# A merge stage whose matmul chains over 512 columns are made as two chains over 256

## The chip, the core and the metric

The kernel runs on one core of a Trainium2 chip. The time is what the device needs for one execution, in microseconds. TensorE (PE) multiplies, VectorE (DVE), ScalarE (ACT) and GpSimd (POOL) do the rest, and SyncE (SP) issues most of the transfers. The kernel before took 2490.46 us, the median of 2 runs (2488.08 to 2492.84).

## The reference

One decoder layer over 2048 tokens of width 1024. The part that the change touches is the merge of four branches with gates that come from the same normalised input:

```python
ys = jnp.stack([ya, yb, yc, yd], axis=2)                      # 4 branches, 256 wide
branch = jnp.einsum('bskw,kwd->bskd', ys, branch_w)           # each to 1024
gates = jax.nn.sigmoid(xn @ merge_gate_w + merge_gate_b).reshape(b, s, 4, d)
merged = jnp.sum(gates * branch, axis=2)
return merged @ w_out
```

Ahead of it stands the projection of the input and the four branches themselves, behind it a router and a layer of 32 experts of which each token takes two, and a last normalisation.

## The kernel before

The whole program is one core's, written engine by engine with semaphores by hand. It has three stages one behind the other: the branches (to about 457 us of the span), the merge with its output projection and the router (to about 1571 us), and the experts.

In the merge the tokens are taken in TRIPS = 4 chunks of TM = 512. A chunk has UNITS = 32 units, one for each of 8 blocks of 128 output channels (d) and 4 branches (k). A unit makes two products with 512 token columns on the moving side and 128 channels as weights:

- the gate chain, over KD = 8 tiles of the input width, into `gbank` (two PSUM banks by turns);
- the branch chain, over 2 tiles of the branch's width, into `bbank` (two other banks by turns).

All operands are float32 split in two parts, high and low, of the type float32r, and each product of tiles is three matmuls: high by high, low activations by high weights, high activations by low weights. So a gate chain is 24 matmuls and a branch chain 6. A PSUM bank holds 128 x 512 float32, which is the whole output of a chain. `unit` (line 1559) waits and calls `product` (line 1552) twice. Unit 0's gate chain alone is made by `first_product` (line 1542), which the change leaves as it is. In the profile the weights are `w_hi` and `w_lo`, the input's parts `xn_hi` and `xn_lo`, the branches' `ys_hi` and `ys_lo`, and the banks `mrgps`.

Around it, for each unit: SP loads the unit's weights (640 KB, four units ahead); ACT writes `w_hi` (line 1449) and DVE `w_lo` (line 1676) for the next unit; ACT makes the tanh of the gate from `gbank` (line 1476) once the gate chain is full; DVE multiplies it with `bbank` (line 1693) once the branch chain is full, and adds it to the sum over the branches (line 1696). PE waits for the split weights (`w_split`), for the gate bank (`gate_free`) and for the branch bank (`prod_free`) of two units before. After the 32 units of a chunk, `project` (line 1577) multiplies the merged rows with `w_out`, also with matmuls of 512 columns.

Of the kernel before, what the change touches and what calls it, by code (L numbers as in the profile page):

```python
# [1256 lines left out]
def merge_branches(nc, io, dram, logits, done_sems, x_hi, x_lo, w_raw, w_in, act_raw):  # L1257


    TM = 512  # L1260
# [10 lines left out]
    with ExitStack() as ctx:  # L1271
        def sb(name, shape, dt=F32):
            return ctx.enter_context(nc.sbuf_tensor(name, shape, dt))
# [11 lines left out]
        w_hi, w_lo = sb("w_hi", [P, 2, WK, P], F32R), sb("w_lo", [P, 2, WK, P], F32R)  # L1285
# [255 lines left out]
        def _(pe):  # L1541
# [8 lines left out]
                return last  # L1550

            def product(bank, u, w_tiles, tiles):
                for kk, (hi, lo) in zip(w_tiles, tiles):
                    for j, (w, x) in enumerate(((w_hi, hi), (w_hi, lo), (w_lo, hi))):
                        last = pe.matmul(bank[:], w[:, u % 2, kk], x, start=(kk == w_tiles[0] and j == 0),  # L1555
                                         stop=(kk == w_tiles[-1] and j == 2))
                return last

            def unit(m, i):
                u = m * UNITS + i  # L1560
                k = i % NBR
                x_tiles = [(x_hi[:, a], x_lo[:, a]) for a in range(KD)]
                if u:
                    pe.wait_ge(w_split, u + 1)
                if u >= 2:
                    pe.wait_ge(g_free, u - 1)
                if m and i == 0:
                    for c in range(2):
                        pe.wait_ge(xp_in[c], 32 * m)
                (product(gbank[u % 2], u, range(KD), x_tiles) if u else first_product(gbank[0], x_tiles)).then_inc(g_full, 1)  # L1570
                if i in (0, 2):
                    pe.wait_ge(act_split, PIECES * m + i // 2 + 1)
                if u >= 2:
                    pe.wait_ge(b_free, u - 1)
                product(bbank[u % 2], u, range(KD, WK), [(ys_hi[:, a], ys_lo[:, a]) for a in (2 * k, 2 * k + 1)]).then_inc(b_full, 1)
# [983 lines left out]
```

## Time and profile before

| | before |
|---|---|
| median of the runs | 2490.46 us |
| span of the profiled execution | 2490.9 us |
| PE busy | 2344.6 us |
| DVE busy | 1374.7 us |
| ACT busy | 1107.2 us |
| mean granted clock of PE | 0.973 |

The span is that of one execution, taken by the profiler from its first to its last instruction. "Busy" is the time in which an engine had at least one instruction under way. PE has two rows: PE for matmuls, PEld for the weight load that each matmul needs. A matmul's record is longer than the distance to the next one's start, since they are pipelined; where a line of the timeline merges n like instructions, that distance is the merged length less one record's, over n - 1. A granted clock of 1.00 is 2.4 GHz, 0.50 is 1.2 GHz.

### The profile page before, as it was taken

The numbers are of one execution on the slowest core, as the hardware profiler recorded it, in microseconds if no ns is written. First come the engines' busy times: TensorE is split into PE (matmuls) and PEld (weight loads), VectorE is DVE, ScalarE is ACT, GpSimd is POOL, SyncE is SP. The second block draws the span as 40 slices with busy tenths as digits, with TensorE's granted clock in tenths as the row PEclk, the third lists the DMA queues.
The fourth block names the chain that finished last, engine by engine and source line by source line (L and its number), as shares of the span: only waits on it lengthen the run. The fifth ranks groups of instructions, "written<-read, shape, count | busy, mean of one in ns | idle before, by whom it ended". The sixth has DMA issues, their size and how long they took to land. (4 is left out here: it accounts for less than half of the span.)

```text
span 2490.9 us, 33940 instructions
## 1 busy us (share of the span) xinstructions
PE 2344.6 (94%) x11340; PEld 1842.1 (74%) x11341; DVE 1374.7 (55%) x2038; ACT 1107.2 (44%) x1410; POOL 675.7 (27%) x516
## 2 busy tenths in 40 slices
PE   6999989999999999999999999499999999999991
PEld 5777768788888888888888887377667776677771
DVE  7697767644443444444443444656555655557565
ACT  4534333233333333333333332367556665567663
POOL 3831101100000000000000000277555756558771
PEclk9999999999999999999999999699999999999995
DMA  7964846443463335433453323398778888789987
GB/s 216 354 245 161 317 155 203 125 129 96 131 215 126 99 114 188 151 120 95 152 192 93 95 85 126 137 336 318 269 260 290 300 293 288 261 306 365 326 289 287
DMA packets 314109, 517.42 MB, mean 208 GB/s; under 512 B 35420, under 2 KB 213856, under 8 KB 297632
## 3 DMA queue, kind: packets, MB, share of 16 engines
q1 hardware_dynamic: 297520, 458.44, 52.4%
q0 software_dynamic: 16496, 57.74, 9.3%
q8 instruction: 59, 0.97, 0.2%
q14 instruction: 34, 0.28, 0.0%
HBM read 431.17 MB, written 84.94 MB: 207 GB/s over the span
## 5 line engine op out<-in xcount | busy, mean ns | idle before, releaser
L1555 PE MATMUL mrgps<-xn_hi,w_hi 128*128 128x512 f32 x1016 | 397.0, 391 | 0.0
L1555 PE MATMUL mrgps<-xn_lo,w_hi 128*128 128x512 f32 x1016 | 395.4, 389 | 0.0
L1555 PE MATMUL mrgps<-xn_hi,w_lo 128*128 128x512 f32 x1016 | 395.4, 389 | 0.0
L2088 POOL TENSOR_TENSOR w_lo<-w_raw,w_hi 128x1024 fp32r<-128x1024 f32 x128 | 343.6, 2835 | 0.0
L2252 PE MATMUL exps<-w_hi,x_room 128*128 128x512 f32 x1024 | 331.5, 400 | 3.5 <-DVEq L2423 3.0
L1476 ACT ACTIVATE gt<-mrgps,mb 128x512 f32<-128x512 f32 x128 | 88.3, 690 | 507.1 <-PE mrgps L1555 500.5
L1827 POOL MEMSET x_ident<- 128x128 f32 x1 | 0.2, 200 | 1110.8 <-POOLq L1271 1110.8
L2083 DVE TENSOR_TENSOR w_lo<-w_raw,w_hi 128x2048 fp32r<-128x2048 f32 x127 | 285.4, 2306 | 0.0
L1693 DVE SCALAR_TENSOR_TENSOR tmp<-gt,mrgps 128x512 f32<-128x512 f32 x96 | 66.0, 687 | 384.9 <-PE mrgps L1555 384.9
L2073 ACT ACTIVATE w_hi<-w_raw 128x2048 fp32r<-128x2048 f32 x128 | 239.1, 1921 | 9.1 <-DMA w_raw<-in_expert_w_dram 9.0
L2252 PEld LDWEIGHTS exps<-w_hi,x_room 128*128 128x128 f32 x1024 | 193.4, 189 | 63.4 <-issue 16.9
L1555 PEld LDWEIGHTS mrgps<-xn_hi,w_hi 128*128 128x128 f32 x1016 | 190.7, 188 | 40.0 <-issue 0.6
L1555 PEld LDWEIGHTS mrgps<-xn_hi,w_lo 128*128 128x128 f32 x1016 | 190.7, 188 | 39.8
L1555 PEld LDWEIGHTS mrgps<-xn_lo,w_hi 128*128 128x128 f32 x1016 | 190.7, 188 | 38.9
L1676 DVE TENSOR_TENSOR w_lo<-w_raw,w_hi 128x1280 fp32r<-128x1280 f32 x128 | 191.0, 1492 | 24.9 <-ACT w_hi L1449 22.8
L1449 ACT ACTIVATE w_hi<-w_raw 128x1280 fp32r<-128x1280 f32 x128 | 163.2, 1275 | 92.7 <-PE mrgps L1555 89.2
L2252 PE MATMUL exps<-w_lo,x_room 128*128 128x512 f32 x512 | 202.3, 395 | 0.0
L704 PE MATMUL mixps<-xn_hi,win_hi 128*128 128x512 f32 x416 | 166.7, 401 | 13.5 <-POOL win_lo L450 7.8
L704 PE MATMUL mixps<-xn_lo,win_hi 128*128 128x512 f32 x416 | 163.7, 393 | 0.0
L704 PE MATMUL mixps<-xn_hi,win_lo 128*128 128x512 f32 x416 | 163.6, 393 | 0.0
L2203 POOL DMA_INDIRECT residual<-ysb,row_of x49 | 105.8, 2160 | 182.9 <-ACT ysb L2403 131.6
L2079 ACT ACTIVATE w_hi<-w_raw 128x1024 fp32r<-128x1024 f32 x128 | 127.5, 1051 | 16.6 <-issue 6.4
(449 smaller groups left out, 4150.2 us busy)
## 6 DMA issues: line engine op xcount, KB each, us to landing
w_raw<-in_expert_w_dram SPq DMA_DIRECT2D x192, 1024.0 KB, 8.8
w_raw<-in_merge_gate_w_dram SPq DMA_DIRECT2D x128, 512.0 KB, 4.0
win_hi<-w_in_parts SPq DMA_DIRECT2D x42, 512.0 KB, 4.1
win_lo<-w_in_parts SPq DMA_DIRECT2D x42, 512.0 KB, 5.6
w_raw<-in_branch_w_dram SPq DMA_DIRECT2D x128, 128.0 KB, 4.1
wout<-in_w_out_dram SPq DMA_DIRECT2D x64, 256.0 KB, 4.7
w_raw<-in_x_dram SPq DMA_DIRECT2D x16, 512.0 KB, 7.8
branch_rows<-in_x_dram SPq DMA_DIRECT2D x16, 512.0 KB, 5.8
```

The lines of the kernel that those rows point to most:

```text
L704: last = pe.matmul(ring.bank(key)[:], w[:, n % NW, cols], x[:, k], start=(k + j == 0), stop=(k == KD - 1 and j == 2))
L1449: act.activation(w_hi[:, u % 2].rearrange("p k n -> p (k n)"), w_raw[:, k].rearrange("p k n -> p (k n)"), ACT.Copy).then_inc(w_hi_set, 1)
L1476: act.activation(gt[:], gbank[u % 2][:], ACT.Tanh, scale=0.5, bias=mb[:, u % NBR, u % UNITS // NBR:u % UNITS // NBR + 1]).then_inc(g_free, 1)
L1555: last = pe.matmul(bank[:], w[:, u % 2, kk], x, start=(kk == w_tiles[0] and j == 0), stop=(kk == w_tiles[-1] and j == 2))
L1676: dve.tensor_tensor(lo, w_raw[:, u % NBR].rearrange("p k n -> p (k n)"), hi.bitcast(F32), ALU.subtract).then_inc(w_split, 1)
L1693: dve.scalar_tensor_tensor(tmp[:] if k else a, gt[:], 1.0, bbank[u % 2][:], ALU.add, ALU.mult).then_inc(b_free, 1)
L2073: act.activation(self.hi13[:, i], self.raw13[:, i], ACT.Copy).then_inc(self.high13, 1)
L2079: act.activation(self.hi2[:, f], self.raw2[:, f], ACT.Copy).then_inc(self.high2, 1)
L2083: eng.tensor_tensor(self.lo13[:, i], self.raw13[:, i], self.hi13[:, i].bitcast(F32), ALU.subtract).then_inc(self.split13, 1)
L2088: eng.tensor_tensor(self.lo2[:, f], self.raw2[:, f], self.hi2[:, f].bitcast(F32), ALU.subtract).then_inc(self.split2, 1)
L2203: pool.indirect_dma_start(dram["h"], bass.IndirectOffsetOnAxis(row_of[0:n], 0), ysb[0:n].rearrange("p c n -> p (c n)"), None, compute_op=A ...
L2252: last = pe.matmul(bank[:], x[:, k], weights[:, 2 * w + k // 4, cols], start=(k + i == 0), stop=(k == KD - 1 and i == 2))
```

## The change

`product` gets an outer loop over the two halves of the columns. The first half's chain, over all tiles and all three parts, fills columns 0 to 255 of the bank; then the second chain fills columns 256 to 511, with the same weights in the same order. Start and stop flags are set for each half. What is returned, and so what signals, is the last matmul of the second half.

```diff
             def product(bank, u, w_tiles, tiles):
-                for kk, (hi, lo) in zip(w_tiles, tiles):
-                    for j, (w, x) in enumerate(((w_hi, hi), (w_hi, lo), (w_lo, hi))):
-                        last = pe.matmul(bank[:], w[:, u % 2, kk], x, start=(kk == w_tiles[0] and j == 0),
-                                         stop=(kk == w_tiles[-1] and j == 2))
+                for half in range(2):
+                    cols = slice(half * TM // 2, (half + 1) * TM // 2)
+                    for kk, (hi, lo) in zip(w_tiles, tiles):
+                        for j, (w, x) in enumerate(((w_hi, hi), (w_hi, lo), (w_lo, hi))):
+                            last = pe.matmul(bank[:, cols], w[:, u % 2, kk], x[:, cols], start=(kk == w_tiles[0] and j == 0),
+                                             stop=(kk == w_tiles[-1] and j == 2))
                 return last
```

On PE, in the third unit of the first chunk, the end of the gate chain and the start of the branch chain stand before like this (columns at the end: partitions by columns of the output; names as in the profile; the semaphores waited for in brackets):

```order
L1555 MATMUL mrgps<-xn_hi,w_hi 128x512
L1555 MATMUL mrgps<-xn_lo,w_hi 128x512
L1555 MATMUL mrgps<-xn_hi,w_lo 128x512
L1555 MATMUL mrgps<-ys_hi,w_hi 128x512 [waits prod_free,act_split]
L1555 MATMUL mrgps<-ys_lo,w_hi 128x512
L1555 MATMUL mrgps<-ys_hi,w_lo 128x512
L1555 MATMUL mrgps<-ys_hi,w_hi 128x512
L1555 MATMUL mrgps<-ys_lo,w_hi 128x512
L1555 MATMUL mrgps<-ys_hi,w_lo 128x512
L1555 MATMUL mrgps<-xn_hi,w_hi 128x512 [waits gate_free,w_split]
```

With the change the same branch chain of the same unit on PE, from its first matmul to its last:

```order
L1557 MATMUL mrgps<-ys_hi,w_hi 128x256 [waits prod_free,act_split]
L1557 MATMUL mrgps<-ys_lo,w_hi 128x256
L1557 MATMUL mrgps<-ys_hi,w_lo 128x256
L1557 MATMUL mrgps<-ys_hi,w_hi 128x256
L1557 MATMUL mrgps<-ys_lo,w_hi 128x256
L1557 MATMUL mrgps<-ys_hi,w_lo 128x256
L1557 MATMUL mrgps<-ys_hi,w_hi 128x256
L1557 MATMUL mrgps<-ys_lo,w_hi 128x256
L1557 MATMUL mrgps<-ys_hi,w_lo 128x256
L1557 MATMUL mrgps<-ys_hi,w_hi 128x256
L1557 MATMUL mrgps<-ys_lo,w_hi 128x256
L1557 MATMUL mrgps<-ys_hi,w_lo 128x256
```

Six matmuls became twelve of half the width; the first six go to the left half of the bank, the others to the right. The waits stand where they stood, ahead of the chain's first matmul.

The step from this chain to the next unit's gate chain on PE, with the change:

```order
L1557 MATMUL mrgps<-ys_hi,w_hi 128x256
L1557 MATMUL mrgps<-ys_lo,w_hi 128x256
L1557 MATMUL mrgps<-ys_hi,w_lo 128x256
L1557 MATMUL mrgps<-xn_hi,w_hi 128x256 [waits gate_free,w_split]
L1557 MATMUL mrgps<-xn_lo,w_hi 128x256
L1557 MATMUL mrgps<-xn_hi,w_lo 128x256
```

The order of chains is the old one, and the next gate chain (48 matmuls now, 24 before) begins after both halves of the branch chain.

## Rows read from the trace of the kernel before

**Rows 1.** The page's table of engines: busy us (share of the span), instructions.
```profile
PE 2344.6 (94%) x11340; PEld 1842.1 (74%) x11341; DVE 1374.7 (55%) x2038; ACT 1107.2 (44%) x1410; POOL 675.7 (27%) x516
```

**Rows 2.** Busy time by stretch: the units of all four chunks, 468 to 1504 us.
```profile
core 0: us, PE busy (x) PEld busy (x) DVE busy (x) ACT busy (x) POOL busy (x), PEclk, DMA share, GB/s
468.00:1504.00 1036.00, 1033.02 (x4687) 853.33 (x4687) 442.76 (x522) 337.91 (x403) 0.00 (x0) 1.00 0.42 130
```

**Rows 3.** Waits, 475 to 1575 us: us in total, times, longest.
```profile
engine line waited for: us in total, times, longest us
ACT gt L1476 <- PE mrgps L1555: 498.6, 126, 5.6
DVE tmp L1693 <- PE mrgps L1555: 384.9, 96, 7.0
DVE merged L1693 <- PE mrgps L1555: 100.2, 28, 6.4
```

**Rows 4.** Groups of PE by form: count, busy us, mean ns, idle before them.
```profile
L1555 PE MATMUL mrgps<-xn_hi,w_hi 128*128 128x512 f32 x1016 | 397.0, 391 | 0.0
L1555 PE MATMUL mrgps<-xn_lo,w_hi 128*128 128x512 f32 x1016 | 395.4, 389 | 0.0
L1555 PE MATMUL mrgps<-ys_hi,w_hi 128*128 128x512 f32 x256 | 99.6, 389 | 0.0
...
L1555 PEld LDWEIGHTS mrgps<-xn_lo,w_hi 128*128 128x128 f32 x1016 | 190.7, 188 | 38.9
```

**Rows 5.** Timeline of the merge: start us, length us, engine, line, operands.
```profile
1000.13 0.39 PE L1555 MATMUL mrgps<-xn_lo,w_hi 128*128 128x512 f32 x1
1000.14 0.19 PEld L1555 LDWEIGHTS mrgps<-xn_hi,w_lo 128*128 128x128 f32 x1
...
1000.36 0.39 PE L1555 MATMUL mrgps<-xn_hi,w_lo 128*128 128x512 f32 x1
1000.36 0.19 PEld L1555 LDWEIGHTS mrgps<-xn_hi,w_hi 128*128 128x128 f32 x1
...
1007.61 0.39 PE L1555 MATMUL mrgps<-xn_lo,w_hi 128*128 128x512 f32 x1
```

**Rows 6.** Timeline at line 1546, and its stretch with the granted clock.
```profile
460.17 0.63 PE L1546 MATMUL mrgps<-xn_hi,w_hi 128*128 128x512 f32 x1
...
463.58 0.63 PE L1546 MATMUL mrgps<-xn_hi,w_hi 128*128 128x512 f32 x1
...
460.00:464.00 4.00, 4.00 (x10) 3.04 (x10) 3.69 (x3) 3.79 (x3) 1.46 (x3) 0.50 1.02 140
```

**Rows 7.** Timeline, durations (ns, min/median/max) and clock of float32r matmuls of 96, 2 columns.
```profile
1607.96 3.62 PE L1916 MATMUL rtps<-x_room,V 128*128 128x96 f32 x16 [3.71 <-ACT x_room L1884]
...
L1916 PEld LDWEIGHTS rtps<-x_room,V x16: 288/333/338, 1607.9 to 1611.1; 128*128 128x128 f32 x16
L1916 PE MATMUL rtps<-x_room,V x16: 411/411/420, 1608.0 to 1611.2; 128*128 128x96 f32 x16
...
L1902 PE MATMUL rtps<-tok,V x16: 352/352/373, 1600.7 to 1603.9; 128*128 128x2 f32 x16
...
1600.68 3.57 PE L1902 MATMUL rtps<-tok,V 128*128 128x2 f32 x16 [10.42 <-DVE V L2004]
...
1600.70:1603.80 3.10, 3.10 (x15) 3.10 (x15) 2.73 (x2) 0.34 (x2) 0.00 (x0) 0.50 0.00 0
1608.00:1611.00 3.00, 3.00 (x15) 3.00 (x15) 3.00 (x3) 2.65 (x10) 0.40 (x1) 0.50 0.63 180
```

**Rows 8.** Timeline of loads beside plain float32 matmuls of 128 columns, with clock.
```profile
154.82 1.86 PEld L764 LDWEIGHTS mixps<-u,BT 128*128 128x128 f32 x16 [0.97 <-ACT toeplitz L626]
...
154.80:156.60 1.80, 1.78 (x15) 1.78 (x16) 1.76 (x3) 0.00 (x0) 0.00 (x0) 1.00 0.00 0
```

**Rows 9.** Timeline of plain float32 matmuls of 512 columns, with clock.
```profile
230.78 3.60 PE L789 MATMUL mixps<-branch_rows,glw 128*128 128x512 f32 x8
...
230.80:234.00 3.20, 3.20 (x9) 1.45 (x8) 0.87 (x2) 0.69 (x1) 0.00 (x0) 1.00 0.61 201
```

## The prediction, made before the changed kernel ran

> **What bounds the kernel now.** The first view is the page's table of engines. TensorE (PE) is busy for 94% of the span, VectorE for 55%, ScalarE for 44% [rows 1]. That average covers three stages, so the second view is the table of stretches. It shows the stretch in which the changed line runs, 468 to 1504 us: PE busy 1033.0 of 1036.0 us, VectorE 442.8, ScalarE 337.9, DMA share 0.42, granted clock 1.00 throughout [rows 2]. There is no idle time on PE that a slower or faster PE could swallow or leave behind. The view of waits says the same from the other side: the longest waits of ScalarE (498.6 us, the tanh of the gate) and of VectorE (384.9 and 100.2 us, the gate product) are waits for these matmuls [rows 3]. So in this stage the time is the number of matmuls times the distance from one start to the next, and I call that distance the pitch.
>
> The busy "mean ns of one" (389 to 391) is not the pitch, because the records of neighbouring matmuls overlap. The count and sum are the useful part: the groups of line 1555 hold 3 x 1016 + 3 x 256 = 3,816 matmuls [rows 4], which is what the code says (127 gate chains of 24, 128 branch chains of 6). The pitch comes from the timeline: from the start at 1000.13 to that at 1007.61 lie 33 steps, 7.48 / 33 = 226.7 ns [rows 5]. Each has one weight load, which starts within 0.01 us of the matmul before the one it serves: the load for the next matmul runs under the present one. 3,816 x 226.7 ns = 865 us, 35% of the span, is what the change touches.
>
> **The change part by part.** It removes nothing and adds no wait, semaphore, transfer or instruction on another engine. Every matmul of 512 columns becomes two of 256 columns, and every one of these brings its own load of the same 128 x 128 weights, since between the two uses of one weight tile the whole chain passes. So 3,816 matmuls with loads become 7,632. The cost is 3,816 x (2 x p256 - 226.7 ns), and p256, the pitch at 256 columns, is the one unknown. The last matmul of a chain still carries the only signal, so ScalarE, VectorE and the queues see the chains end at the new pace and nothing else. Nothing hides a slower PE here, and a longer stage only gives the others more slack.
>
> The trace has no single-pass matmul of 256 columns at full clock, so p256 is put together from three floors.
>
> *Columns.* At half clock (1.2 GHz) the same kind of matmul, at line 1546, has starts at 460.17 and 463.58, 8 steps: 426 ns for 512 columns, 0.833 ns each, and nothing on top [rows 6]. At 2.4 GHz, the clock of the merge, that is 213.3 ns for 512 columns and 106.7 for 256. p256 can't be lower, since 2 x 106.7 = 213.3.
>
> *Loads.* At half clock, 16 matmuls of 96 columns take 3.62 us: (3.62 - 0.41) / 15 = 214 ns each, and 16 of only 2 columns take 3.57 us: (3.57 - 0.35) / 15 = 215 ns [rows 7]. Their columns would need 80 and 2 ns, so the load sets this pitch, and the columns vanish under it: load and stream overlap fully even where the load is the longer one. At twice the clock the load would need 107 ns, exactly the 106.7 of 256 columns. That it does shorten is in the records: 330 to 333 ns at half clock, 188 at full [rows 4, 7]. Scaling by the record instead gives 214 x 188 / 333 = 121 ns. The nearest row at full clock is one of plain float32, where every record streams its columns twice (430 ns for 512, below). It has loads of 192 ns and a streaming time of 107 ns beside them (two passes over 128 columns): (1.86 - 0.19) / 15 = 111.3 ns [rows 8]. So a tie of the two floors costs little there, 4.6 ns over 106.7.
>
> *The part on top.* At full clock the pitch is 226.7 where the columns need 213.3, so 13.3 ns lie on top. They are not seen at half clock (426 against 426.7), nor in two passes over 512 columns at full clock, where the array takes 426.7 ns and the pitch is (3.60 - 0.59) / 7 = 430 [rows 9]. So they belong to feeding the array and show only when it takes a column at every tick of 2.4 GHz. Whether they come once for each instruction or load, or in proportion to the columns, no row decides, because all such matmuls have 512 columns. Once each gives 106.7 + 13.3 = 120.0; in proportion gives 113.3.
>
> I take once each, 120.0 ns. Other matmuls of 512 columns with the same kind of load keep the 226.7 to the last digit over all combinations of operands, like a fixed step at a change of instruction. It also lies inside the ends for the load alone (111.3 and 121). Then 2 x 120.0 - 226.7 = 13.3 ns, x 3,816 = +50.9 us. All line 1555 matmuls run at full clock [rows 2], so none is to be taken off for slow stretches. The profiled execution's span is 2490.9 us, 0.4 us above the median of the runs, 2490.46, so I add to either: 2490.5 + 50.9 = 2541 us.
>
> A rule speaks much more strongly against the change. The Trainium skill (TensorE: Matmul & The Clock Gate, What overlaps and what doesn't) says that a weight load overlaps matmuls in flight only when its row group differs. Here all rows are used by both, so by that rule a pitch would be 107 + 213 = 320 ns now and 107 + 107 = 213 after, and the change would cost 3,816 x (427 - 320) = +408 us. The trace disagrees: the pitch is 226.7, and each load starts with the matmul before [rows 5]. What this rule would do is the third rival below, priced there from rows.
>
> **The rivals.**
> - *The 13.3 ns go with the columns.* Then p256 is 113.3, two make 226.7, and the time stays at 2490. For it: it is as good a reading of the one size that the trace holds. Against it: one step in sixteen lost at any column has no reason in the records. With the tie row's 111.3 it would even be 2 x 111.3 = 222.6, -15.6 us, 2475. The same skill page (Back-to-back issue gap) gives columns plus 2.5 ns. With it one pair would cost 2.5 ns more than one long matmul, which would be +10 us, 2500; the trace's 226.7 is not the 215.8 of that formula.
> - *Both costs add up.* Load and stream are equally long at 256 columns, and each may wait for the other on top of the 13.3: 106.7 + 13.3 + 4.6 = 124.6, and 3,816 x 22.6 = +86 us, 2577. For it: the load scaled by its record (121) is past 120 already. Against it: the 4.6 may be part of the 13.3.
> - *The loads don't hide at this length.* If a load can begin only when the stream before it is over, p256 is at least 213 and the pair 427: 3,816 x 200 = +764 us, 3255. Rows 7 speak against it, since 96 columns and 2 columns have one pitch. A matmul of 256 columns that takes two passes would cost the same.
> - *Faster by over 2%* needs 2 x p256 under 213.6, that is, columns alone with nothing on top and nothing for the load. No row is that low.
> - *Issue of instructions.* 7,632 more records on PE's two rows. Loads at 111.3 ns run for 16 in a row [rows 8], so issue isn't slower than that; beyond 16 no row tells, and this is part of the second rival.
>
> **How the numbers follow.** Once each (2541): 0.50. With the columns or less (2475 to 2500): 0.25. Both add up, or anything between 2550 and 2600: 0.16. Loads that don't hide, or two passes: 0.07. Faster by over 2%: 0.02. The range leaves out the far case and the lowest end of the second: 2485 to 2578, which holds the likeliest and most of its two neighbours. About 2% is what a measurement of this kernel can tell from no change; that bound lies at 2540.3, almost on my number, so half of the first case falls on either side. Slower by over 2%: 0.25 + 0.16 + 0.07 = 0.48. Within 2%: 0.25 + 0.25 = 0.50. Faster: 0.02.
>
> **What would show it.** In the changed kernel the groups of the merge's line should hold 7,632 matmuls of 128x256. Their pitch in the timeline is the answer: 120 for the forecast, 113 for no change, 125 or more for added costs, 213 and up for loads that don't hide. PE should stay busy over 99% of the merge, the granted clock there 1.00, the branch stage before it and the experts after it as long as before (2490.9 - 1036 = 1455 us together). The forecast is wrong if PE shows idle time in the merge, or if the other two stages move.

## The result, and the profile after

The changed kernel took 2540.83 us (2 runs, 2539.91 to 2541.75) against 2490.46: a ratio of 1.0207, with a 95% interval from 1.0176 to 1.0237. Taken again later in five rounds against the kernel before, it came at 2540.1 us and a ratio of 1.020 (1.0184 to 1.0215). The change costs 50 us, almost exactly 2%.

The page's table of engines after, to be held against [rows 1]:

```profile
span 2540.1 us, 41572 instructions
...
PE 2391.5 (94%) x15156; PEld 2040.3 (80%) x15157; DVE 1376.8 (54%) x2038; ACT 1107.6 (44%) x1410; POOL 671.2 (26%) x516
```

There are 3,816 matmuls and as many loads more, VectorE and ScalarE have the work they had. The groups by form, which answer to [rows 4]:

```profile
L1557 PE MATMUL mrgps<-xn_hi,w_hi 128*128 128x256 f32 x2032 | 576.6, 284 | 0.0
L1557 PE MATMUL mrgps<-ys_hi,w_hi 128*128 128x256 f32 x512 | 144.9, 283 | 0.0
...
L1557 PEld LDWEIGHTS mrgps<-xn_lo,w_hi 128*128 128x128 f32 x2032 | 390.0, 192 | 0.1
```

3 x 2032 + 3 x 512 = 7,632 matmuls. The idle time before the loads fell from 38.9 us to 0.1 in the group shown: by the records a load is now under way at almost every moment. The pitch stands in the timeline, as in [rows 5]:

```profile
1099.79 0.28 PE L1557 MATMUL mrgps<-xn_hi,w_hi 128*128 128x256 f32 x1
1099.91 0.28 PE L1557 MATMUL mrgps<-xn_lo,w_hi 128*128 128x256 f32 x1
1099.91 0.19 PEld L1557 LDWEIGHTS mrgps<-xn_hi,w_lo 128*128 128x128 f32 x1
...
1104.47 0.28 PE L1557 MATMUL mrgps<-xn_hi,w_hi 128*128 128x256 f32 x1
```

From the first to the last of these are 39 steps: 4.68 / 39 = 120.0 ns. The units of all four chunks, from the first matmul of the changed line to the first of the last projection, began and ended like this, before and after. From before:

```profile
467.15 0.39 PE L1555 MATMUL mrgps<-ys_hi,w_hi 128*128 128x512 f32 x1
...
1504.60 0.39 PE L1591 MATMUL mrgps<-wout_hi,merged_hi 128*128 128x512 f32 x1
```

And from after:

```profile
465.07 0.28 PE L1557 MATMUL mrgps<-ys_hi,w_hi 128*128 128x256 f32 x1
...
1555.86 0.40 PE L1593 MATMUL mrgps<-wout_hi,merged_hi 128*128 128x512 f32 x1
```

That is 1037.5 us before and 1090.8 after, +53.3 us. Over all distances between neighbouring matmuls of the line the mean pitch is 227.3 ns before and 120.2 after, and 3,816 x (2 x 120.2 - 227.3) is +50 us. The other 3.3 us lie in the projections (line 1591, 1593 after), whose distances add up to 133.6 us before and 136.9 after. The rest of the span went from 1453.4 to 1449.3 us, so the spans differ by 49.2. These 4 us are the difference of two single executions in stages that the change doesn't touch. PE was busy for 1079.40 us of 1084 in the stage, and ScalarE waited longer for the gate chains (537.9 us in the stretch from 475 to 1625, 498.6 before [rows 3]), so the 50 us lie in the pitch. The open question was what the 13.3 ns on top of the columns are.

### The profile page after: what moved, and what is told of

Same layout as the page of the kernel before. It is cut to its first block and busy times, and to the rows that moved or that the text cites. A ratio compares the mean times of both kernels' runs of the same rounds, so it can differ in the third digit from the quotient of the medians.

```text
span 2540.1 us, 41572 instructions
## 1 busy us (share of the span) xinstructions
PE 2391.5 (94%) x15156; PEld 2040.3 (80%) x15157; DVE 1376.8 (54%) x2038; ACT 1107.6 (44%) x1410; POOL 671.2 (26%) x516
## 5 line engine op out<-in xcount | busy, mean ns | idle before, releaser
L1557 PE MATMUL mrgps<-xn_hi,w_hi 128*128 128x256 f32 x2032 | 576.6, 284 | 0.0
L1557 PE MATMUL mrgps<-xn_hi,w_lo 128*128 128x256 f32 x2032 | 575.0, 283 | 0.0
L1557 PE MATMUL mrgps<-xn_lo,w_hi 128*128 128x256 f32 x2032 | 574.9, 283 | 0.0
L1557 PEld LDWEIGHTS mrgps<-xn_hi,w_hi 128*128 128x128 f32 x2032 | 389.9, 192 | 0.8 <-issue 0.6
L1557 PEld LDWEIGHTS mrgps<-xn_lo,w_hi 128*128 128x128 f32 x2032 | 390.0, 192 | 0.1
L1557 PEld LDWEIGHTS mrgps<-xn_hi,w_lo 128*128 128x128 f32 x2032 | 390.0, 192 | 0.0
L2254 PE MATMUL exps<-w_lo,x_room 128*128 128x512 f32 x512 | 202.4, 395 | 0.0
L704 PE MATMUL mixps<-xn_hi,win_hi 128*128 128x512 f32 x416 | 166.9, 401 | 13.4 <-POOL win_lo L450 8.0
L1557 PE MATMUL mrgps<-ys_lo,w_hi 128*128 128x256 f32 x512 | 144.9, 283 | 0.0
```

Source lines behind the costliest of these rows:

```text
L704: last = pe.matmul(ring.bank(key)[:], w[:, n % NW, cols], x[:, k], start=(k + j == 0), stop=(k == KD - 1 and j == 2))
L1557: last = pe.matmul(bank[:, cols], w[:, u % 2, kk], x[:, cols], start=(kk == w_tiles[0] and j == 0), stop=(kk == w_tiles[-1] and j == 2))
L2254: last = pe.matmul(bank[:], x[:, k], weights[:, 2 * w + k // 4, cols], start=(k + i == 0), stop=(k == KD - 1 and i == 2))
```

## The experiments

**1. The pitch of other forms.** A probe in the kernel before: 48 matmuls of one form, to a bank that is free, between the gate and the branch chain of units 12 to 26 of the second chunk.

```diff
+            def probe(u, i):
+                n, wn, dt = {12: (512, 128, F32R), 13: (384, 128, F32R), ...
+                pe.wait_ge(r_free, MT)
+                for r in range(48):
+                    w, x = w_hi[:, u % 2, r % KD], x_hi[:, r % KD]
...
+                    pe.matmul(ps[7][0:wn, 0:n], w[:, 0:wn], x[:, 0:n], start=(r == 0), stop=(r == 47))
```

> The kernel before, with matmuls that write to an unused bank added between the gate and the branch chain of units 12 to 26 of the second chunk, 48 of one form in each unit; the output is unchanged. It measures the distance from one matmul to the next (the pitch) by itself. Theory 1 (a step of 13.3 ns once for each matmul on top of its columns, under a floor of the load): float32r with 128 weight columns at 512, 448, 384, 320 and 256 columns: 226.7, 200.0, 173.3, 146.7, 120.0 ns; at 192, 128 and 64 the load's floor, 107 to 112. Theory 2 (the load alone takes 120 ns at full clock, and 256 columns only look like columns plus 13.3): 120 also at 192, 128 and 64. Theory 3 (13.3 ns belong to the size of the load): with 64 weight columns, 512 and 256 columns come at 220 and 113.3, where theory 1 without the load's size keeps 226.7 and 120.0. 64 weight columns and 128 columns: 60 to 67. Plain float32, 512 and 256 columns: two records each, 430 and about 215. bfloat16, 512 columns: 226.7 if the step is there for any type, about 216 if it comes from feeding four bytes a column. Time: about 124 us of added work, 2615 us.

Measured, from its timeline (a run of 48 in one row; pitch = (length less one record) / 47):

```profile
843.70 8.51 PE L1575 MATMUL mrgps<-xn_hi,w_hi 128*128 128x384 f32 x48
...
872.75 5.92 PE L1575 MATMUL mrgps<-xn_hi,w_hi 128*128 128x256 f32 x48
885.33 5.50 PE L1575 MATMUL mrgps<-xn_hi,w_hi 128*128 128x192 f32 x48
897.50 5.47 PE L1575 MATMUL mrgps<-xn_hi,w_hi 128*128 128x128 f32 x48
...
925.11 11.20 PE L1575 MATMUL mrgps<-xn_hi,w_hi 128*64 128x512 f32 x48
942.95 5.61 PE L1575 MATMUL mrgps<-xn_hi,w_hi 128*64 128x256 f32 x48
955.22 3.04 PE L1575 MATMUL mrgps<-xn_hi,w_hi 128*64 128x128 f32 x48
...
1040.77 10.31 PE L1575 MATMUL mrgps<-half_x,half_w 128*128 128x512 bf16 x47
```

| form (columns, weight columns) | pitch, ns | over the columns |
|---|---|---|
| float32r 512 / 448 / 384, 128 | 226.7 / 202.7 / 173.9 | 13.4 / 16.0 / 13.9 |
| float32r 320 / 256, 128 | 146.6 / 119.8 | 13.3 / 13.1 |
| float32r 192 / 128, 128 | 111.2 / 110.5 | the load's floor |
| float32r 64, 128 | 111.6, then 213.5 | the load's floor, at full and then at half clock |
| float32r 512 / 256 / 128, 64 | 230.0 / 113.5 / 60.0 | 16.7 / 6.8 / 6.7 |
| plain float32 512 / 256, 128 (each of two records) | 429.1 / 215.8 | 2.4 / 2.5 |
| bfloat16 512 / 256, 128 | 215.8 / 109.4 | 2.5 / 2.7 |

The time of the run was 2646 us against 2488.71, more than expected. The plain float32 forms alone made two records for each of their 96 matmuls, which the estimate of the added work had counted once.

The form of 64 columns began at the same floor of 111 to 112 ns; then the granted clock fell (1.00 up to 913 us, 0.68 in the mean of 913 to 916, 0.50 behind it), and its last seven steps are 213 to 214 ns. So the load's floor is twice as long at half clock, as [rows 7] have it.

Theory 2 falls: the load's floor at full clock is 111, not 120. Theory 1 holds in four of the five lengths from 256 to 512, but not at 448. And theory 3 is half right: with half the load 6.7 ns lie on top at 256 columns, but 16.7 at 512, more than with the whole load. So the size of the step is 13.3 in the merge's forms, but it isn't a fixed step. In bfloat16 it is missing: 512 columns take 215.8 ns. That is what the Trainium skill (TensorE: Matmul & The Clock Gate, Back-to-back issue gap) gives, columns plus 2.5 ns, while for float32r the trace's 226.7 lies 10.9 ns over it.

**2. Only the gate chains halved.**

```diff
-                for kk, (hi, lo) in zip(w_tiles, tiles):
+                parts = 2 if len(w_tiles) == KD else 1
+                for part in range(parts):
+                    cols = slice(part * TM // parts, (part + 1) * TM // parts)
+                    for kk, (hi, lo) in zip(w_tiles, tiles):
```

> Only the gate chains are made as two chains of 256 columns, the branch chains stay at 512. Theory 1, cost for each matmul: 3,048 of the 3,816 matmuls are doubled, 49.2 us x 3,048 / 3,816 = +39.3 us, 2530 us, pitch 120.2 in the gate chains and 226.7 in the branch chains. Rival, cost for each chain (a step when a chain begins or the half of the bank changes): 127 of 255 chains, +24.5 us, 2515 us.

Measured: 2528.97 us, ratio 1.0167 (1.015 to 1.0184), +40 us on the 2488.71 of the same chip: cost for each matmul, not for each chain. But the branch chains, left at 512 columns, didn't keep their 226.7 ns:

```profile
601.02 0.40 PE L1558 MATMUL mrgps<-ys_hi,w_hi 128*128 128x512 f32 x1
601.26 0.40 PE L1558 MATMUL mrgps<-ys_lo,w_hi 128*128 128x512 f32 x1
601.49 0.39 PE L1558 MATMUL mrgps<-ys_hi,w_lo 128*128 128x512 f32 x1
601.72 0.40 PE L1558 MATMUL mrgps<-ys_hi,w_hi 128*128 128x512 f32 x1
601.96 0.39 PE L1558 MATMUL mrgps<-ys_lo,w_hi 128*128 128x512 f32 x1
602.18 0.39 PE L1558 MATMUL mrgps<-ys_hi,w_lo 128*128 128x512 f32 x1
```

The steps here are 0.22 to 0.24 us, over all branch chains 231.3 ns in the mean.

**3. The two halves next to each other,** so that the second of a pair needs the very weights of the first.

```diff
-                        last = pe.matmul(bank[:], w[:, u % 2, kk], x, start=(kk == w_tiles[0] and j == 0),
-                                         stop=(kk == w_tiles[-1] and j == 2))
+                        for half in range(2):
+                            cols = slice(half * TM // 2, (half + 1) * TM // 2)
+                            last = pe.matmul(bank[:, cols], w[:, u % 2, kk], x[:, cols], start=(kk == w_tiles[0] and j == half == 0),
+                                             stop=(kk == w_tiles[-1] and j == 2 and half == 1))
```

> The two halves of the columns stand next to each other for each weight tile, so the second matmul of a pair needs the very weights that the first one had. Theory 1, cost for each matmul with its load: as in the changed kernel, pitch 120, 2541 us. Rival, cost for a change of weights: nothing on top for the second of each pair, pitch 120 and 107 by turns, 2490 us; the same if the second load were left out.

Measured: 2538.88 us, ratio 1.0197 (1.0179 to 1.0215), mean pitch 120.2. The loads in its trace:

```profile
L1557 PEld LDWEIGHTS mrgps<-xn_hi,w_hi 128*128 128x128 f32 x2032 | 316.9, 192 | 1.0 <-issue 0.6
```

With the other five groups these are 7,632 loads for 7,632 matmuls: every matmul brings its load even where the weights are there already, and pays the same. The order of the halves is no matter.

**4. Chains of 128 columns.** The change with four parts for two.

> Each chain as four chains of 128 columns. The columns need only 53 ns, so the pitch is the floor of the load at full clock, which no run showed for float32r. Theory 1: 107 to 111.3 ns, 3,816 x (4 x 107 - 226.7) = +768 us to 3,816 x (4 x 111.3 - 226.7) = +834 us, 3259 to 3325 us. Theory 2 (the load takes 120): 3,816 x (480 - 226.7) = +967 us, 3457 us. If 13.3 ns came on top of columns alone, with the load hidden: 4 x 66.7, +153 us, 2644 us.

Measured: 3328.72 us, one run. From its timeline:

```profile
1199.76 0.28 PE L1557 MATMUL mrgps<-xn_hi,w_hi 128*128 128x128 f32 x1
...
1200.88 0.28 PE L1557 MATMUL mrgps<-xn_lo,w_hi 128*128 128x128 f32 x1
```

These are 10 steps in 1.12 us. The mean pitch is 111.7 ns and 3,816 x (4 x 111.7 - 227.3) = +838 us on the 2488.71 of the same chip, which is 3326, just over the range of theory 1. This is the floor of the load at full clock, and it sets the pitch of the changed line.

**5. Only the branch chains halved.** As in 2, with the parts the other way round.

> Only the branch chains are made as two chains of 256 columns, the gate chains stay at 512. Theory 1, 13.3 ns for each added matmul: 768 x 13.3 = +10.2 us on the kernel before, ratio 1.004; the 512-column matmuls of the gate chains stay at 226.7 ns. Rival, that matmuls of 512 columns which follow a run of 256 become slower (231 ns in the branch chains of the kernel with halved gate chains): 3,048 x 4.6 = +14 us more, +24 us, ratio 1.010.

Measured: 2503.37 us, ratio 1.0058 (1.0044 to 1.0071), +14.5 us on 2488.91; more than the 10.2 of theory 1 (ratio 1.004), less than the 24 of the rival. Its trace shows the gate chains of 512 columns slowed at their start alone:

```profile
600.20 0.40 PE L1558 MATMUL mrgps<-xn_hi,w_hi 128*128 128x512 f32 x1
600.43 0.40 PE L1558 MATMUL mrgps<-xn_lo,w_hi 128*128 128x512 f32 x1
600.67 0.39 PE L1558 MATMUL mrgps<-xn_hi,w_lo 128*128 128x512 f32 x1
...
602.49 0.39 PE L1558 MATMUL mrgps<-xn_lo,w_hi 128*128 128x512 f32 x1
602.72 0.39 PE L1558 MATMUL mrgps<-xn_hi,w_lo 128*128 128x512 f32 x1
602.95 0.39 PE L1558 MATMUL mrgps<-xn_hi,w_hi 128*128 128x512 f32 x1
```

A gate chain of 512 columns behind a run of 256 starts at uneven steps (0.23 and 0.24) and settles at 226.7 ns after its sixth matmul. The second to sixth matmul of a chain come at 235, 229, 232, 230 and 228 ns in the mean over all chains, where before they came at 227 to 228. So 226.7 is a state into which the stream of matmuls falls, and a branch chain of six (experiment 2) never gets there.

**6. What the step goes by.** The probe with other sizes.

> As the first probe, 48 matmuls of one form in each of 15 units of the second chunk, all float32r. It asks what the time on top of the columns goes by. Theory 3a, 6.7 ns for each 64 weight columns of the load: 512 columns with 96, 64 and 32 weight columns 223, 220 and 217 ns; 256 columns with 96, 64 and 32: 117, 113, 110. Theory 3b, one in sixteen of the moving columns, and a part that goes by the load's size only at short streams: 448, 384 and 320 columns with 64 weight columns at 198, 170 and 142; 128 columns with 32 weight columns at 57. With 128 weight columns, 480, 352 and 288 columns: 213.3, 160.0 and 133.3 by a fixed 13.3 on top. Time about 124 us over the kernel before.

```profile
823.38 11.20 PE L1575 MATMUL mrgps<-xn_hi,w_hi 128*64 128x512 f32 x48
841.22 9.88 PE L1575 MATMUL mrgps<-xn_hi,w_hi 128*64 128x448 f32 x48
...
886.83 11.28 PE L1575 MATMUL mrgps<-xn_hi,w_hi 128*32 128x512 f32 x48
904.79 5.82 PE L1575 MATMUL mrgps<-xn_hi,w_hi 128*32 128x256 f32 x48
```

With 32 weight columns, 512 and 256 columns take 231.6 and 117.8 ns; with 64, 448 columns take 202.4; with 96, 512 columns take 230.0; with 128, 480, 352 and 288 columns take 216.6, 161.1 and 131.6 (213.3, 160.0 and 133.3 were expected). Both theories fall. The part on top lies between 7 and 18 ns. It changes with the load's size (512 columns: 226.7 with 128 weight columns, 230.0 with 96 and 64, 231.6 with 32) and with the columns, but by no simple rule in either, and the steps within a run repeat in patterns (with 64 weight columns and 512 columns 224, 227, 234, 230, 236, 229, and again). Two patterned accesses that meet looked likely, so the next question was where the operands lie.

**7. Where the operands lie.** The probe with 512 columns, and the start of the columns or of the weights moved within the tile. A column is four bytes.

> As the first probe, all float32r. It asks whether the time on top of the columns depends on where the operands lie. If it goes by the addresses of stream and load (a clash in the memory), then 512 columns with the columns' start moved by 16, 64 or 256, or the weights' by 16 or 64, come at pitches other than 226.7, and the same two tiles each time at one fixed value. If it goes by the phase of load against stream alone, all of these stay at 226.7. If it comes from adding into the bank, a chain of its own for each matmul (start and stop set on each) takes it away: 213 to 216 ns for 512 columns and 107 to 109 or the load's 111 for 256; if not, 226.7 and 120 stay.

```profile
843.62 11.04 PE L1573 MATMUL mrgps<-xn_hi,w_hi 128*128 128x512 f32 x48
861.30 11.17 PE L1573 MATMUL mrgps<-xn_hi,w_hi 128*128 128x512 f32 x48
879.16 11.04 PE L1573 MATMUL mrgps<-xn_hi,w_hi 128*128 128x512 f32 x48
896.84 11.04 PE L1573 MATMUL mrgps<-xn_hi,w_hi 128*128 128x512 f32 x48
914.52 11.36 PE L1573 MATMUL mrgps<-xn_hi,w_hi 128*128 128x512 f32 x48
932.54 11.04 PE L1573 MATMUL mrgps<-xn_hi,w_hi 128*128 128x512 f32 x48
```

In this order: the same two tiles each time 226.7; columns moved by 16: 229.2; by 64 and by 256: 226.7; weights moved by 16: 233.4; by 64: 226.7. A chain of its own for each matmul changed nothing (226.7 and 119.8), so it isn't the adding in the bank. With the same sizes the place alone moves the pitch.

**8. Which distance.**

> As the probe of operand places (all float32r, 128 weight columns, 48 matmuls a form), now with the columns' start or the weights' start moved by 8 to 56 columns of four bytes against the tile. In that probe a shift of 16 (64 bytes) took 512 columns from 226.7 to 229 (columns) or 233.4 ns (weights), and one of 64 or 256 left them. Theory: the time goes by how far stream and load lie apart within 256 bytes, so shifting both by 16 gives 226.7 again, and some distances may lie under 226.7; 256 columns with the weights moved by 16 come at another pitch than 120.0. Rival: it goes by the load's own start within 256 bytes, then shifting both by 16 gives 233, and the columns' shift does little.

```profile
862.73 11.32 PE L1572 MATMUL mrgps<-xn_hi,w_hi 128*128 128x512 f32 x48
880.70 11.36 PE L1572 MATMUL mrgps<-xn_hi,w_hi 128*128 128x512 f32 x48
898.73 11.15 PE L1572 MATMUL mrgps<-xn_hi,w_hi 128*128 128x512 f32 x48
...
1042.75 11.08 PE L1572 MATMUL mrgps<-xn_hi,w_hi 128*128 128x512 f32 x48
1060.48 5.82 PE L1572 MATMUL mrgps<-xn_hi,w_hi 128*128 128x256 f32 x48
1072.97 5.93 PE L1572 MATMUL mrgps<-xn_hi,w_hi 128*128 128x256 f32 x48
```

| weights' start less columns' start, bytes within 256 | 512 columns, ns |
|---|---|
| 0 | 226.7 |
| 32, 64, 96 | 233.3, 233.4, 234.2 |
| 128 (weights moved; columns moved) | 232.4; 233.3 |
| 160, 192, 224 | 233.4, 229, 233.3 |

Weights moved by 48 columns gave 228.9 and columns moved by 16 gave 229.2, which is the same distance of 192 bytes; weights by 24 and columns by 40 both gave 234.2. Both moved by 16 settled at 226.7 after its first ten steps. So with 128 weight columns and 512 columns the distance within 256 bytes counts, not the places themselves, and 0 is the best. The distance isn't all: at distance 0 the 448 columns of experiment 1 keep 16.0 ns on top and the smaller loads of experiment 6 up to 18.3. For 256 columns 0 isn't the best: 64 bytes apart came at 117.8, where 0 and 128 gave 120.0.

**9. The same in the experts.** In the kernel before the merge's operands all start at 160 within 256 bytes of a partition in the compiled program, while the experts' loads (`x_room`, `hT_hi`) start at 64 and the streamed weights (`w13_hi`, `w2_hi`) at 160. That is a distance of 160 bytes, for which the table above has 233.4 ns. The added buffer moves `x_room` and everything placed behind it, `hT_hi` among it.

```diff
+        self.room_ahead = sb("room_ahead", [P, 24], F32)
         self.x_room = sb("x_room", [P, 2 * KD * P + TT * (NB + 2)], F32R)
```

> The kernel before with 96 unused bytes ahead of the buffer of the experts' turned rows (weights of the experts' matmuls), so that they start at the same byte within 256 as the streamed expert weights, as the operands of the merge do; nothing else is changed. In the experts 2,304 float32r matmuls of 512 columns stood at 231 to 238, mean 233.4 ns. Theory (place decides): they come at 226.7, 2,304 x 6.7 = -15 us, 2475 us, ratio 0.994. Rival (the other engines' traffic in the experts makes them 233): no change, 2490 us.

In the timeline of the kernel before, the experts' matmuls stood like this, 15 steps in 3.50 us, 233.3 ns each:

```profile
1641.26 0.63 PE L2252 MATMUL exps<-w_hi,x_room 128*128 128x512 f32 x2
...
1644.76 0.63 PE L2252 MATMUL exps<-w_hi,x_room 128*128 128x512 f32 x2
```

Measured: 2477.1 us, ratio 0.9956 (0.9942 to 0.9969), -11 us. It is faster than the kernel before and the changed one. The same matmuls in its timeline:

```profile
1641.24 0.62 PE L2253 MATMUL exps<-w_hi,x_room 128*128 128x512 f32 x2
...
1645.32 0.62 PE L2253 MATMUL exps<-w_hi,x_room 128*128 128x512 f32 x2
```

18 steps in 4.08 us are 226.7 ns. So it was not the other engines' traffic. The gain is 11 us for the 15 expected: without the waits (steps under 245 ns) the experts' matmuls come at 227.4 ns in the mean where it was 233.4, but a part of the gain went into the longer steps (waits, and some at half clock), and with these all their steps add up to 523.4 us for 534.4.

**10. The changed kernel with its weights 64 bytes apart.**

```diff
+        w_ahead = sb("w_ahead", [P, 16])
         w_hi, w_lo = sb("w_hi", [P, 2, WK, P], F32R), sb("w_lo", [P, 2, WK, P], F32R)
```

> The changed kernel with 64 unused bytes ahead of w_hi, so that the merge's weights start 64 bytes past the streamed tiles within 256; nothing else is changed. The probe showed 117.8 ns for 256 columns at this distance, 120.0 at none. Theory (place decides in the real chains too): 3,816 x (2 x 117.8 - 226.7) = +34 us on the kernel before, 2522 us, ratio 1.014. Rival (only the probe's repeated tiles show it): as the changed kernel, +51 us, 2540 us, ratio 1.020.

Measured: 2500.57 us, ratio 1.0044 (1.003 to 1.0059), +13 us where the changed kernel has +50: better than either expectation. Five of the six runs lie between 2496.86 and 2502.42 us, one at 2490.60. The changed line's matmuls in the first chunk, 475 to 675 us (count in brackets), first after the change:

```profile
475.00:675.00 200.00, 200.00 (x1669) 200.00 (x1668) 1.00 0.37 109
```

then with the 64 bytes:

```profile
475.00:675.00 200.00, 200.00 (x1767) 200.00 (x1766) 1.00 0.39 115
```

The counts take in the matmuls cut by the edges, so this is 119.9 ns after the change and 113.3 with the 64 bytes. It isn't the same everywhere: in the second chunk, and at the start of the third and the fourth, the pitch is 117.8, as in the probe, elsewhere 113.3, and 115.0 in the mean. 3,816 x (2 x 115.0 - 227.3) = +10 us. So at one place there are two states as well, and what chooses between them wasn't tried.

**11. The kernel before with the same 64 bytes.**

> The kernel before, matmuls of 512 columns, with the same 64 unused bytes ahead of w_hi. In the probe 512 columns with the weights 64 bytes on came at 233.4 ns, 226.7 at no distance. Theory (place decides): 3,816 x 6.7 = +25 us, 2513 us, ratio 1.010, and then the halved chains at this place (2500 us) would be the faster ones. Rival (in the real chains 512 columns gain from the shift as 256 did, 115.0 instead of 117.8): 228 to 231 ns, +5 to +16 us, ratio 1.002 to 1.006.

Measured: 2513.46 us, ratio 1.0097 (1.0082 to 1.0111), +22 us on 2491.55. The line's matmuls from 475 to 675 us, as above:

```profile
475.00:675.00 200.00, 200.00 (x858) 161.13 (x858) 1.00 0.37 110
```

That is 233.3 ns; with the few steps over 300 ns the mean is 233.8, and 3,816 x (233.8 - 227.3) is +25 us. At this distance halving the chains makes the kernel faster: 2500.57 against 2513.46 us, 0.5%. The two were measured on different chips, each beside the kernel before, and their ratios' intervals (1.003 to 1.0059 and 1.0082 to 1.0111) lie apart.

## Why the prediction was right, and where it was not

- **The bound.** Right. 50 of the stage's 53 us are added pitch, PE stayed busy for over 99% of it, and the rest of the span moved by 4 us.
- **The count and the sum.** Right: 7,632 matmuls, p256 = 120.0 in the timeline (120.2 in the mean), +50 us by the sum from the traces, +50 us measured, 2541 forecast and 2540.83 found. That it came this close is in part luck, since the reason for 120.0 does not hold (below). The bound of 2% lay at 2540.3, and the result fell on it too.
- **Columns and loads.** Right as floors. The load's floor at full clock, put between 107 and 121 with 111.3 as the nearest row, is 110.5 to 111.7 (experiments 1 and 4). The tie of load and stream costs nothing on top of 120, so the rival in which both costs add up is out at this placement. That the loads don't hide at this length is out as well.
- **"I take once each, 120.0 ns" is the step that failed as a reason.** The number is right for this placement of the operands, but it is no fixed step at a change of instruction. With 128 weight columns 512 columns have between 13.4 and 21 ns on top, 256 between 6.6 and 13.3, and for one form it is the distance between load and stream within 256 bytes that decides, with a state to settle into. With the weights 64 bytes on, the changed kernel stands 13 us over the kernel before instead of 50, and 13 us under the kernel before with the same 64 bytes (experiments 10 and 11). The argument "keep the 226.7 to the last digit over all combinations of operands" left out rows that the trace before held: 2,304 matmuls of the experts with the same form stood at 231 to 238 ns. They were there to be read, and would have said that 13.3 is not fixed. The lines that do keep 226.7 (704, 1555, 1591) all have a distance of 0 in the compiled program. That the step shows whenever the array takes a column at every tick of 2.4 GHz fell too: bfloat16 does that and has 2.5 ns on top (experiment 1).
- **The rival "with the columns"** (113.3, no change) is out as a rule, too, but its number turned up: 113.3 ns is what most of the matmuls take in experiment 10, and there the changed kernel costs +13 us against the kernel before at its own placement.
- **Issue of instructions** isn't what sets 120 ns: 15,264 matmuls at a mean of 111.7 ns ran through the merge in experiment 4.
- **The rule on overlap.** At 256 columns the pitch is 120.0 ns, and loads and matmuls start together in the timeline after. So a load of the same rows runs under the stream also where it is as long as the stream. The rule of the Trainium skill (TensorE: Matmul & The Clock Gate, What overlaps and what doesn't) disagrees with this trace as it did with [rows 5]. By that rule the pitch would have been 213 ns, an estimate from the 107 ns of stream and the 107 ns of load in the prediction.

## What to carry to other kernels

Where a stage is bound by TensorE, halving the columns of a float32r matmul doubles the loads. Whatever lies on top of the columns then comes with each half (2 x 13.3 for 13.3 ns here, but 2 x 6.6 for 20 ns with the weights 64 bytes on), and at 192 columns and fewer the load of 128 weight columns sets the pitch (111 ns here). Take the pitch from the distance between starts, compare it between all places that have the same form, and where it differs look at where the operands lie before blaming other engines: 96 unused bytes ahead of one buffer gave this kernel 11 us.

## What was not expected

- The pitch of float32r matmuls with 128 weight columns depends on the distance of the weights' start from the columns' start within 256 bytes: 226.7 ns at 0, 229 at 192, 232 to 234 at the other six multiples of 32 bytes for 512 columns; 120.0 at 0 and 128, 113.3 or 117.8 at 64 for 256 columns. bfloat16 and two-pass float32 had only 2.4 to 2.7 ns on top, at the one place tried.
- The stream settles. Behind a run of 256 columns some five matmuls of 512 columns come at 228 to 235 ns before 226.7 is reached (experiment 5).
- What inside the chip makes these patterns, and what puts parts of experiment 10 into the slower of its two states, stays open.
